# Loading the first operands of a decoder layer in other pieces and from another queue

## The chip, the cores and the metric

The program runs on one core of a Trainium2 chip. The metric is the device time of one execution in microseconds; the number given for a kernel is the median of its runs. The core has five engines that matter here: TensorE (PE, with its weight loads PEld), VectorE (DVE), ScalarE (ACT), GpSimd (POOL) and SyncE (SP), and 16 DMA engines that carry what SP, ACT and POOL issue.

## The reference

One decoder layer on 256 tokens of width 2048, all in float32. One wide input projection feeds two mixers:

```python
proj = h @ w_in[l]
hq, hf, hi, hg, aq, ackv, aiq, aik, aiw, gate_a, gate_b = split_columns(proj, IN_SIZES)
ya = hgrn2_branch(hq, hf, hi, hg, lower_bounds[l], hg_norm_g[l]) @ w_branch_a[l]
yb = dsa_branch(aq, ackv, aiq, aik, aiw, kv_norm_g[l], ...) @ w_branch_b[l]
mix = (jax.nn.sigmoid(gate_a) * ya + jax.nn.sigmoid(gate_b) * yb) @ w_mix_out[l]
h = layer_norm(ALPHA * h + mix, ln1_g[l], ln1_b[l])
h = layer_norm(ALPHA * h + memory_cross_attention(h, mem, ...), ln2_g[l], ln2_b[l])
h = layer_norm(ALPHA * h + peer_ffn(h, w_pq[l], peer_keys[l], peer_u[l], peer_v[l]), ln3_g[l], ln3_b[l])
```

`peer_ffn` picks 128 of 16,384 experts for each token and gathers a row of 2048 from each of two tables for each pick. The change touches only the first projections: the latents (`ackv`), the index keys (`aik`, `aiw`) and the first forget-gate columns (`hf`).

## The kernel before

The 256 tokens are two blocks of 128 (`tb` 0 and 1). A block goes through the trunk (all projections and mixers, the cross-attention, the expert query), and then through the expert rows. The gathers of block 0's expert rows run beside the trunk of block 1.

All weights of the trunk are cut into **units** of 256 output columns: one unit is 128 partitions x 16 k-tiles x 256 columns of float32, 2 MB. `load_order()` lists the units. SP loads them one after another into a **ring of three slots** (`W[0]` to `W[2]`, `load_unit`); a unit that takes a slot for the second time first waits on `proj_done` until TensorE has finished with the unit that was there. The order at the start is `U_CKV` (slot 0), `U_IK` (slot 1), `U_HG` (slot 2), `U_HG+1` (slot 0 again), the constants `C`, `U_HG+2` (slot 1), and so on. In this text the units from `U_HG` on are called HG0, HG1, HG2.

TensorE takes the same order: `latents(0)` is 16 matmuls of 256 columns on `U_CKV`, `index_keys(0)` 16 matmuls of 144 columns on `U_IK`, then `pair(...)` calls of two units each, the first with HG0 and HG1 (32 matmuls of 128 columns each). The trace has two records for each of these matmuls.

The tokens of block 0, transposed, are the tile `xt` (1 MB, a row of 512 bytes for each partition and k-tile). Before, POOL's queue loads `xt` in eight pieces (L655), with the semaphores `x_in`, and SP's queue loads `U_CKV` in eight pieces of two k-tiles (L580), with `w0_in`. TensorE's `first_pieces(k)` waits for both before every second k-tile. `U_IK` and HG0 are loaded whole (L524). After its eight pieces POOL waits for the last one, sets two constants (L657, L658) and issues eight small loads (L659 to L666). SP issues nothing else at the start, and ACT issues no DMA at all.

Of the kernel before, what the change touches and what calls it, by code (L numbers as in the profile page):

```python
# [15 lines left out]
P = 128  # L16
# [3 lines left out]
KT = D // P  # L20
UN = 256
# [19 lines left out]
NE = PEER_HEADS * PK  # L41
BATCH = 4
BATCHES = NE // BATCH
PIECES = 8
QUADS = HEADS // 4
RING = 3
SLOTS = 6
# [23 lines left out]
U_CKV, U_IK = 0, 1  # L71
# [30 lines left out]
def load_order():  # L102

    order = [(0, u) for u in units_of(0) if u < U_PQ] + [(1, U_CKV), (0, U_PQ), (1, U_IK)]
    order += [(0, u) for u in units_of(0) if u > U_PQ]
    return order + [(1, u) for u in units_of(1) if u not in (U_CKV, U_IK)]
# [5 lines left out]

ASIDE = {(0, U_PQ + 2): 0, (0, U_PQ + 3): 1}
APART = (0, U_PQ + 7)
RINGED = [key for key in load_order() if key not in ASIDE and key != APART]
RING_AT = {key: n for n, key in enumerate(RINGED)}

# [156 lines left out]
def trunk_layer(nc, x_tok, x_cols, mem_cols, units, const, hits, rel_bias, lb_logits, hg_norm, ln2_cols, kv_g, ik_g, ik_b,  # L274
# [3 lines left out]
    with ExitStack() as ctx:  # L278
        def sem(name):
            return ctx.enter_context(nc.semaphore(name))  # L280
# [191 lines left out]
            sem(n) for n in ("const_in", "mem_in", "row_in", "rb_in", "rb_out"))  # L472
        norm_rows_in = [sem(f"norm_rows_in{n}") for n in range(TB)]
        ln_in = [sem(f"ln_in{n}") for n in range(TB)]
        x_in = [sem(f"x_in{n}") for n in range(PIECES)]
        w0_in = [sem(f"w0_in{n}") for n in range(PIECES - 1)]
        x1_in = sem("x1_in")
        th_in = [sem(f"th_in{n}") for n in range(2)]
        ukv_in = [sem(f"ukv_in{n}") for n in range(2)]
# [38 lines left out]
        def _(sp):  # L518
# [56 lines left out]


            x_block = x_cols.rearrange("p (k t) -> p k t", k=KT)
            for n in range(PIECES):
                cols = slice(n * 4096 // PIECES, (n + 1) * 4096 // PIECES)
                sp.dma_start(W[0][:, cols], units[U_CKV][:, cols]).then_inc(w_landed[0] if n == PIECES - 1 else w0_in[n], 16)  # L580

            for tb, u in load_order():
                if (tb, u) != (0, U_CKV) and (tb, u) not in ASIDE and (tb, u) != APART:
                    load_unit(tb, u)
                if tb == 0 and u == U_CQ + 6:
                    load_aside(0, U_PQ + 2)
                if tb == 0 and u == U_CO:
                    load_apart(*APART)
                if tb == 0 and u == U_CO + 4:
                    load_aside(0, U_PQ + 3)  # L590
                if tb == 0 and u == U_HG + 1:
                    sp.dma_start(C, const).then_inc(const_in, 16)
                if u == U_GA + 6:

                    sp.wait_ge(ot_ps, QUADS * (tb + 1))
                    for pair in range(2):
                        load_low_rank(tb, pair)
                if u == (sparse_unit("AQ", 1) if tb else sparse_unit("AQ", 0)) + 1:
                    for g in range(2):
                        load_bias(tb, g)  # L600
                if tb == 0 and u in KV_AT[0]:

                    j = KV_AT[0].index(u)
                    sp.wait_ge(kv_ps, j + 1)
                    for pair in range(2 * j + 2, 2 * j + 4):
                        load_low_rank(tb, pair)
                    if j < 2:
                        load_bias(tb, j + 2)
                if tb == 1 and u in KV_AT[1]:

                    pair = 2 + KV_AT[1].index(u)
                    sp.wait_ge(kv_ps, 4 + pair - 1)
                    load_low_rank(tb, pair)
                    load_bias(tb, pair)
                if tb == 0 and u == U_WB + 2:

                    sp.dma_start(xt.rearrange("p (k t) -> p k t", k=KT), x_block[:, :, P:2 * P]).then_inc(x1_in, 16)
                if tb == 0 and u == U_CQ + 2:

                    sp.dma_start(row_kv, kv_g.partition_broadcast(P)).then_inc(norm_rows_in[1], 16)  # L620
                    sp.dma_start(row_ikg, ik_g.partition_broadcast(P)).then_inc(norm_rows_in[1], 16)
                    sp.dma_start(row_ikb, ik_b.partition_broadcast(P)).then_inc(norm_rows_in[1], 16)
                if tb == 1 and u == U_MIX:
                    load_vectors(0)
                if tb == 1 and u == U_MIX + 5:
                    sp.wait_ge(kept_out, 48)
                    for m in range(2):
                        load_kept(m)
                if tb == 1 and u == U_CQ + 4:

                    sp.wait_ge(lnrow_ps, 2)
                    load_vectors(1)
                if tb == 1 and u in (U_CQ + 6, U_CO):
                    load_kept(2 if u < U_CO else 3)
                if u == (U_PQ + 2 if tb else U_PQ):

                    sp.wait_ge(proj_done, computed(tb, U_CO + UPM - 1))
                    sp.dma_start(keys_t, keys_cols).then_inc(keys_in, 16)
# [10 lines left out]

        @block.gpsimd  # L650
        def _(pool):
            x_block = x_cols.rearrange("p (k t) -> p k t", k=KT)
            for n in range(PIECES):
                ks = slice(n * KT // PIECES, (n + 1) * KT // PIECES)
                pool.dma_start(xt.rearrange("p (k t) -> p k t", k=KT)[:, ks, :], x_block[:, ks, 0:P]).then_inc(x_in[n], 16)  # L655
            pool.wait_ge(x_in[PIECES - 1], 16)
            nc.gpsimd.memset(eps_ln, LN_EPS).then_inc(eps_set, 1)  # L657
            nc.gpsimd.memset(eps_rms, RMS_EPS).then_inc(eps_set, 1)  # L658
            pool.dma_start(lbr, lb_logits).then_inc(row_in, 16)  # L659
            pool.dma_start(hgn, hg_norm).then_inc(row_in, 16)  # L660
            pool.dma_start(inside(small, 136, 2 * KT), ln2_cols).then_inc(ln2c_in, 16)
# [64 lines left out]
        def _(pe):  # L726
            mm = nc.tensor.matmul

            def unit(tb, u, step, at, rows, act_t, width=P, halves=(0, 1), ks=range(KT), inputs=None, cols=UN):

                s = STEP[step]
                w, bank = weights(tb, u), PJ[s % 4]
                parts = 2 if not rows or width > P else 1
                for n in [n for n in halves if n < parts]:
                    if n == 0 and ks[0] == 0:
                        if (tb, u) != (0, U_CKV):
                            pe.wait_ge(*weights_in(tb, u))
                        if at == 0 and s >= 4:
                            pe.wait_ge(evac_done, bank_free(s))
                    for k in ks if n == halves[0] else range(KT):  # L740
                        if inputs and n == 0:
                            inputs(k)
                        if rows:
                            lhs = act_t[:, k * width + n * P:k * width + (n + 1) * P]
                            rhs = tile_of(w, k)[:, 0:cols]
                            first = at + n * UN
                        else:
                            lhs = tile_of(w, k)[:, n * P:(n + 1) * P]
                            rhs = act_t[:, k * width:(k + 1) * width]
                            first = at + n * width  # L750
                        ins = mm(bank[:, first:first + rhs.shape[1]], lhs, rhs, start=k == 0, stop=k == KT - 1)  # L751
                    if n == parts - 1 and k == KT - 1:
                        ins.then_inc(proj_done, 1)
# [14 lines left out]
            def unit_ended(tb, u, step, at, act_t):  # L768

                w, s = weights(tb, u), STEP[step]  # L770
                for k in range(BEGUN, KT):
                    ins = mm(PJ[s % 4][:, at:at + UN], act_t[:, k * P:(k + 1) * P], w[:, k * UN:(k + 1) * UN],
                             start=False, stop=k == KT - 1, skip_group_check=True)
                ins.then_inc(proj_done, 1)

            def pair(tb, u, step, rows, act_t, inputs=None):
                unit(tb, u, step, 0, rows, act_t, inputs=inputs)
                unit(tb, u + 1, step, UN, rows, act_t)
# [51 lines left out]
                return nc.tensor.transpose(dst, src, ident)  # L830

            def first_pieces(k):
                if k % (KT // PIECES) == 0:
                    piece = k // (KT // PIECES)
                    pe.wait_ge(x_in[piece], 16)
                    pe.wait_ge(w_landed[0] if piece == PIECES - 1 else w0_in[piece], 16)

            def second_block(k):
                if k == 0:
# [228 lines left out]
                unit(tb, U_CKV, (tb, "S0", 0), 0, True, xt, inputs=second_block if tb else first_pieces)  # L1068

            def index_keys(tb):  # L1070
                unit(tb, U_IK, (tb, "S0", 0), UN, True, xt, cols=IK_COLS)

            def trunk(tb):

# [3 lines left out]
                    index_keys(0)  # L1078
                for j in range(QUADS):
                    for n, name in enumerate(("F", "Q", "I", "G")):  # L1080
                        pair(tb, U_HG + 8 * j + 2 * n, (tb, name, j), name == "I", xt)
                        if j:
                            hg_steps[n](first + j - 1)
                        elif name == "I":
# [173 lines left out]
        def _(act):  # L1258
            chain = Chain(act, act_chain)
            fn = nc.scalar.activation  # L1260

            def mark(ins, s, value):

# [1064 lines left out]
```

## Time and profile before

| | us |
|---|---|
| median of 3 runs | 2970.11 |
| lowest, highest | 2969.86, 2970.15 |
| span of the profiled execution | 2966.0 |
| TensorE busy | 2542.4 (86%) |
| VectorE, GpSimd, ScalarE busy | 1430.7, 833.1, 449.1 |
| bytes moved by DMA | 1088.98 MB, mean 367 GB/s |

The span goes from the first to the last instruction of the profiled execution; the measured time also has what lies around it, 4.1 us here (2970.11 less 2966.0). In the page's row of 40 slices each slice is 74 us: the start, which the change touches, is half of the first slice, so that it has to be read from the queries with a window and not from the page.

### The profile page before, as it was taken

What the parts mean: (1) busy time and instruction counts of PE and PEld (TensorE: products, weight loads), DVE (VectorE), ACT (ScalarE), POOL (GpSimd) and SP (SyncE); (2) the same over time, 40 slices, a digit from 0 to 9 for tenths busy, and PEclk for the clock granted to TensorE, in tenths of its full rate; (3) what the DMA queues carried; (4) which work ended last, traced back from release to release, by engine and by line L of the source; (5) the groups of instructions that cost most, each with busy time, mean ns of one, the idle gap of its engine ahead of it and who ended that gap; (6) DMA issues with size and microseconds to landing.
All of it is one profiled execution on the core that took longest, in us unless ns stands there. A gap on an engine that the chain in (4) does not pass through costs nothing. (4 is left out here: it accounts for less than half of the span.)

```text
span 2966.0 us, 35344 instructions
## 1 busy us (share of the span) xinstructions
PE 2542.4 (86%) x14940; PEld 2099.9 (71%) x14940; DVE 1430.7 (48%) x1841; ACT 449.1 (15%) x981; POOL 833.1 (28%) x551
## 2 busy tenths in 40 slices
PE   8999999999999999999994997689798866665555
PEld 8999998998999899999984886578673322222212
DVE  0124401000241176775447665646658757556666
ACT  1221100121111012111100220011110112111111
POOL 1000000000000033233213433324245565655663
PEclk9999999999999999999997999889899888887887
DMA  8776488877848899999999999999999999999997
GB/s 341 272 296 233 172 327 305 296 298 279 307 168 345 308 373 425 422 405 424 425 425 420 414 422 423 423 409 423 412 374 422 421 422 422 421 421 422 421 422 327
DMA packets 125437, 1088.98 MB, mean 367 GB/s; under 512 B 13640, under 2 KB 20472, under 8 KB 27488
## 3 DMA queue, kind: packets, MB, share of 16 engines
q1 hardware_dynamic: 48448, 533.74, 45.6%
q0 software_dynamic: 76832, 552.99, 45.0%
q8 instruction: 118, 1.93, 0.3%
q14 instruction: 39, 0.32, 0.0%
HBM read 1077.23 MB, written 9.44 MB: 366 GB/s over the span
## 5 line engine op out<-in xcount | busy, mean ns | idle before, releaser
L751 PE MATMUL PS<-arena 128*128 128x128 f32 (+1 forms) x10624 | 1585.0, 311 | 35.7 <-DMA arena<-units 25.4
L751 PEld LDWEIGHTS PS<-arena 128*128 128x128 f32 x10624 | 1471.4, 193 | 136.5 <-DMA arena<-units 29.0
L1752 DVE CUSTOM_DVE_ANT_0 arena<-arena 128x2048 f32<-128x2048 f32 x256 | 586.8, 2292 | 303.8 <-DMA arena<-peer_u,arena 295.2
L1249 PE MATMUL PS<-arena 128*128 128x512 f32 x960 | 513.5, 693 | 244.0 <-DMA arena<-peer_v,arena 225.4
L716 POOL DMA_INDIRECT arena<-peer_u,arena x256 | 419.6, 1639 | 711.5 <-DVE arena L1752 378.9
L1249 PEld LDWEIGHTS PS<-arena 128*128 128x128 f32 x960 | 207.7, 224 | 550.1 <-issue 493.2
L716 POOL DMA_INDIRECT arena<-peer_v,arena x256 | 393.1, 1536 | 497.1 <-DVE arena L1762 157.1
L1762 DVE SCALAR_TENSOR_TENSOR arena<-arena 128x2048 f32<-128x2048 f32 x134 | 315.1, 2352 | 150.2 <-DMA arena<-peer_v,arena 147.3
L1269 ACT ACTIVATE arena<-PS 128x512 f32<-128x512 f32 (+3 forms) x154 | 79.4, 516 | 1131.4 <-PE PS L751 867.9
L784 PE MATMUL PS<-arena 128*128 128x128 f32 x1792 | 202.6, 275 | 3.4 <-DVE arena L1984 3.2
L784 PEld LDWEIGHTS PS<-arena 128*128 128x128 f32 x1792 | 201.3, 192 | 5.1 <-DVE arena L1984 3.6
L830 PE MATMUL PS<-arena 128*128 128x128 f32 x214 | 37.4, 309 | 101.2 <-DVE arena L2150 30.5
L1713 ACT ACTIVATE arena<-arena 128x128 f32<-128x128 f32 x122 | 49.0, 402 | 495.6 <-PE PS L1249 494.9
L830 PEld LDWEIGHTS PS<-arena 128*128 128x128 f32 x214 | 28.8, 159 | 109.0 <-issue 33.1
L683 POOL DMA_DIRECT2D arena<-ln_rows x2 | 1.3, 644 | 363.8 <-DVE arena L2150 363.8
L1973 DVE TENSOR_TENSOR arena<-arena 128x1024 f32<-128x1024 f32 x64 | 78.4, 1225 | 26.1 <-PE PS L784 16.6
L2029 DVE TENSOR_TENSOR arena<-PS,arena 128x512 f32<-128x512 f32 x12 | 8.3, 691 | 130.8 <-PE PS L935 112.3
L2045 DVE SCALAR_TENSOR_TENSOR arena<-arena 128x512 f32<-128x512 f32 x16 | 11.1, 692 | 117.0 <-ACT arena L1269 116.9
L673 POOL DMA_DIRECT2D rb_scratch<-arena x8 | 4.6, 569 | 216.6 <-ACT arena L1269 216.6
L2091 DVE TENSOR_REDUCE arena<-PS 128x1 f32<-128x256 f32 x8 | 3.4, 425 | 101.7 <-PE PS L1028 101.7
L1885 DVE TENSOR_TENSOR arena<-PS,arena 128x512 f32<-128x512 f32 x8 | 5.5, 692 | 96.5 <-ACT arena L1316 96.5
L1923 DVE TENSOR_TENSOR arena<-arena 128x512 f32<-128x512 f32 x8 | 5.5, 693 | 89.3 <-ACT arena L1269 89.2
(210 smaller groups left out, 1244.6 us busy)
## 6 DMA issues: line engine op xcount, KB each, us to landing
arena<-units SPq DMA_DIRECT2D x242, 2048.0 KB, 10.5
arena<-w_ukv SPq DMA_DIRECT2D x16, 512.0 KB, 12.0
arena<-ln_rows POOLq DMA_DIRECT2D x4, 1024.0 KB, 16.0
arena<-peer_u,arena POOLq DMA_INDIRECT x256, 24.0
arena<-peer_v,arena POOLq DMA_INDIRECT x256, 24.2
rb_scratch<-arena POOLq DMA_DIRECT2D x8, 384.0 KB, 9.2
arena<-rb_scratch SPq DMA_DIRECT2D x12, 256.0 KB, 11.1
arena<-units SPq DMA_DIRECT2D x8, 256.0 KB, 6.1
```

The lines of the kernel that those rows point to most:

```text
L716: nc.gpsimd.indirect_dma_start(out=rows[b], out_offset=None, in_=peer_u if kind == "U" else peer_v, in_offset=bass.IndirectOffsetOnAxis(ap ...
L751: ins = mm(bank[:, first:first + rhs.shape[1]], lhs, rhs, start=k == 0, stop=k == KT - 1)
L784: ins = mm(bank[:, 0:P], lhs, rhs, start=start and k == 0, stop=k == KT // 2 - 1, skip_group_check=True)
L830: return nc.tensor.transpose(dst, src, ident)
L1249: ins = mm(Y[c], diag[:, n % 4 * P:(n % 4 + 1) * P], rows[b][:, c * 512:(c + 1) * 512], start=n == first_used[tb], stop=False, skip_group_ ...
L1269: mark(fn(dst, src, how, scale=scale), evac_done, evacuated(tb, name, j))
L1713: mark(fn(diag[:, n % 4 * P:(n % 4 + 1) * P], ident, ACT.Copy, scale=gh), diag_done, n)
L1752: mark(v.tensor_tensor_reduce(rows[b], rows[b], h_tok[tb], 1.0, 0.0, ALU.mult, ALU.add, dots[tb][:, e:e + 1]), dot_done, s + 1)
L1762: mark(v.scalar_tensor_tensor(sums[tb], rows[b], gates[tb][:, e:e + 1], sums[tb], ALU.mult, ALU.add), v_summed, summed_to(s))
L1973: mark(v.tensor_tensor(dst, a, b, how), w_summed, 4 * n + i + 1)
L2029: link(v.tensor_tensor(lg, B[2], biases, ALU.add))
L2045: link(v.scalar_tensor_tensor(cols, cols, ALPHA, yz[j % 2], ALU.mult, ALU.add))
```

## The change

- `xt` is issued by ACT's queue in place of POOL's, in five pieces with bounds at the k-tiles 0, 2, 4, 8, 12, 16 (`PIECES`). ACT issues them before its first table load.
- `U_CKV` is issued by SP in the same five pieces; a row of a piece is 2 KB for the first two, 4 KB for the other three (before: 2 KB for all eight).
- `U_IK` and HG0 are issued in four pieces of four k-tiles (`QUARTERS`, rows of 4 KB; before: whole, rows of 16 KB), with semaphores of their own. TensorE waits for each piece ahead of its first k-tile.
- HG0 is computed k-tile by k-tile, both column halves for each (`first_unit`), where before one half went through all k-tiles and then the other. The number and the size of matmuls are the same.
- POOL sets its two constants first, and waits for the last piece of `xt` before its small loads as before.

```diff
-PIECES = 8
+PIECES = (0, 2, 4, 8, 12, 16)
+QUARTERS = (0, 4, 8, 12, 16)
...
+            def load_in_pieces(u, bounds, landed):
+
+                slot = RING_AT[0, u]
+                for first, end in zip(bounds, bounds[1:]):
+                    cols = slice(first * UN, end * UN)
+                    sp.dma_start(W[slot][:, cols], units[stored_at(u)][:, cols]).then_inc(
+                        w_landed[slot] if end == KT else landed[first], 16)
+
+            load_in_pieces(U_CKV, PIECES, w0_in)
+            load_in_pieces(U_IK, QUARTERS, w1_in)
+            load_in_pieces(U_HG, QUARTERS, w2_in)
...
-                pool.dma_start(xt.rearrange("p (k t) -> p k t", k=KT)[:, ks, :], x_block[:, ks, 0:P]).then_inc(x_in[n], 16)
-            pool.wait_ge(x_in[PIECES - 1], 16)
             nc.gpsimd.memset(eps_ln, LN_EPS).then_inc(eps_set, 1)
             nc.gpsimd.memset(eps_rms, RMS_EPS).then_inc(eps_set, 1)
+            pool.wait_ge(x_in[PIECES[-2]], 16)
...
+            def first_unit():
+
+                bank = bank_of(0, "F", 0)
+                for k in range(KT):
+                    if k in QUARTERS:
+                        pe.wait_ge(w2_in[k] if k in w2_in else w_landed[2], 16)
+                    for n in range(2):
+                        ins = mm(bank[:, n * P:(n + 1) * P], tile_of(W[2], k)[:, n * P:(n + 1) * P], xt[:, k * P:(k + 1) * P],
+                                 start=(k, n) == (0, 0), stop=k == KT - 1, skip_group_check=True)
+                ins.then_inc(proj_done, 1)
...
+            for first, end in zip(PIECES, PIECES[1:]):
+                act.dma_start(xt.rearrange("p (k t) -> p k t", k=KT)[:, first:end, :],
+                              x_block[:, first:end, 0:P]).then_inc(x_in[first], 16)
```

How TensorE's queue stands around the border from `U_CKV` (256 columns) over `U_IK` (144 columns) to HG0 and HG1 (128 columns), with the semaphores that an instruction waits for. Before:

```order
L751 MATMUL PS<-arena 128x256 [waits w_landed0,x_in7]
L751 MATMUL PS<-arena 128x256
L751 MATMUL PS<-arena 128x144 [waits w_landed1]
L751 MATMUL PS<-arena 128x144 x15
L751 MATMUL PS<-arena 128x128 [waits w_landed2]
L751 MATMUL PS<-arena 128x128 x31
L751 MATMUL PS<-arena 128x128 [waits w_landed0]
```

And after, from the first quarter of `U_IK` to HG1:

```order
L759 MATMUL PS<-arena 128x144 [waits w_landed1]
L759 MATMUL PS<-arena 128x144 x3
L791 MATMUL PS<-arena 128x128 [waits w2_in0]
L791 MATMUL PS<-arena 128x128 x7
L791 MATMUL PS<-arena 128x128 [waits w2_in4]
L791 MATMUL PS<-arena 128x128 x7
L791 MATMUL PS<-arena 128x128 [waits w2_in8]
L791 MATMUL PS<-arena 128x128 x7
L791 MATMUL PS<-arena 128x128 [waits w_landed2]
L791 MATMUL PS<-arena 128x128 x7
L759 MATMUL PS<-arena 128x128 [waits w_landed0]
```

HG0's one wait for the whole unit has become four, each with eight matmuls behind it; the wait of HG1 for slot 0 stands where it stood.

The queues that issue the loads. ACT's begins, before:

```order
L1257 UNCONDITIONAL_BRANCH [waits barrier_Pool_Activation_PE_DVE_SP_release]
L1284 ACT_TABLE_LOAD
L1284 ACTIVATE arena<-PS 128x256 [waits proj_done]
```

ACT's after:

```order
L1283 UNCONDITIONAL_BRANCH [waits barrier_Pool_Activation_PE_DVE_SP_release]
L1290 DMA arena<-x_cols 128x2x128 x2
L1290 DMA arena<-x_cols 128x4x128 x3
L1315 ACT_TABLE_LOAD
L1315 ACTIVATE arena<-PS 128x256 [waits proj_done]
```

SP's before, from its first instruction on:

```order
L580 DMA arena<-units 128x512 x8
L524 DMA arena<-units 128x4096 x2
L524 DMA arena<-units 128x4096 [waits proj_done]
L592 DMA arena<-const 128x1424
```

SP's after:

```order
L587 DMA arena<-units 128x512 x2
L587 DMA arena<-units 128x1024 x11
L528 DMA arena<-units 128x4096 [waits proj_done]
L604 DMA arena<-const 128x1424
```

The five loads of `xt` have come ahead of ACT's table load, and SP issues thirteen loads where it issued ten before its first wait. That wait, for slot 0, is HG1's in both.

## Rows read from the trace of the kernel before

**Rows 1.** The page's 40 slices of 74 us: busy tenths of TensorE and the DMA engines.
```profile
PE   8999999999999999999994997689798866665555
...
DMA  8776488877848899999999999999999999999997
```

**Rows 2.** TensorE's waits in the first 100 us: total, times, longest.
```profile
PE PS L751 <- DMA arena<-x_cols: 8.3, 3, 6.7
PE PS L751 <- DMA arena<-units: 0.2, 1, 0.2
```

**Rows 3.** Instructions in order of time, 0 to 60 us: start, duration, what.
```profile
0.75 4.17 SPq L580 DMA_DIRECT2D arena<-units  x8
1.29 5.99 POOL L655 DMA_DIRECT2D arena<-x_cols  x8 [0.84 <-POOLq L2321]
4.96 14.05 SPq L524 DMA_DIRECT2D arena<-units  x3
6.65 7.23 PE L751 MATMUL PS<-arena 128*128 128x256 f32 x24 [6.65 <-DMA arena<-x_cols]
14.39 1.13 PE L751 MATMUL PS<-arena 128*128 128x256 f32 x4 [0.50 <-DMA arena<-x_cols]
16.68 6.82 PE L751 MATMUL PS<-arena 128*128 128x256 f32 x36 [1.16 <-DMA arena<-x_cols]
...
23.71 36.62 PE L751 MATMUL PS<-arena 128*128 128x128 f32 x292 [0.21 <-DMA arena<-units]
```

**Rows 4.** SP's issues, 24 to 40 us, same columns: HG3, released by HG0's end.
```profile
31.16 7.47 SPq L524 DMA_DIRECT2D arena<-units  x2
```

**Rows 5.** Issue to landing: HG1 (issued at 18.68) and HG2 (23.53), each alone.
```profile
DMA to landing us min/median/max: 11.6/11.6/11.6
...
DMA to landing us min/median/max: 13.1/13.1/13.1
```

**Rows 6.** Stretches: length, busy by engine, granted clock, DMA share, GB/s.
```profile
0.00:12.00 12.00, 5.35 (x17) 4.00 (x18) 0.00 (x0) 1.28 (x1) 6.19 (x12) 1.00 0.84 265
2.00:4.00 2.00, 0.00 (x0) 0.00 (x0) 0.00 (x0) 0.03 (x1) 2.00 (x4) 1.00 0.83 242
4.00:10.00 6.00, 3.35 (x8) 2.39 (x9) 0.00 (x0) 0.00 (x0) 3.28 (x5) 1.00 1.01 324
10.00:12.00 2.00, 2.00 (x11) 1.61 (x10) 0.00 (x0) 0.00 (x0) 0.00 (x0) 1.00 1.10 352
12.00:22.00 10.00, 8.34 (x39) 6.61 (x38) 0.00 (x0) 0.00 (x0) 4.30 (x10) 0.83 1.01 422
...
16.00:18.00 2.00, 1.32 (x3) 1.08 (x4) 0.00 (x0) 0.00 (x0) 1.32 (x5) 0.70 1.02 434
18.00:20.00 2.00, 2.00 (x8) 1.53 (x7) 0.00 (x0) 0.00 (x0) 2.00 (x5) 0.50 1.04 442
20.00:22.00 2.00, 2.00 (x18) 2.00 (x17) 0.00 (x0) 0.00 (x0) 0.99 (x2) 0.94 0.96 389
```

**Rows 7.** Issue durations of the eight pieces on SP's and on POOL's queue.
```profile
L580 SPq DMA_DIRECT2D arena<-units x8: 392/432/667, 0.7 to 4.3; - x8
...
L655 POOL DMA_DIRECT2D arena<-x_cols x8: 752/786/905, 1.3 to 6.5; - x8
```

**Rows 8.** DMA packets: 475 to 476 us (4 KB rows); 696 to 698 us (512 B).
```profile
DMA packets 112, 0.41 MB, mean 414 GB/s; under 512 B 11, under 2 KB 11, under 8 KB 112
...
DMA packets 1140, 0.58 MB, mean 291 GB/s; under 512 B 2, under 2 KB 1140, under 8 KB 1140
```

**Rows 9.** DMA queues, packets, MB, share: 8 to 12 us, then 1890 to 1900 us.
```profile
q1 hardware_dynamic: 363, 0.77, 56.7%
q0 software_dynamic: 243, 0.67, 50.2%
...
q1 hardware_dynamic: 202, 2.79, 65.7%
q0 software_dynamic: 208, 1.52, 36.1%
```

More of the change, by code:

```diff
@@ L114 @@
 APART = (0, U_PQ + 7)
+PIECEWISE = ((0, U_CKV), (0, U_IK), (0, U_HG))
 RINGED = [key for key in load_order() if key not in ASIDE and key != APART]
@@ L474, in trunk_layer @@
         ln_in = [sem(f"ln_in{n}") for n in range(TB)]
-        x_in = [sem(f"x_in{n}") for n in range(PIECES)]
-        w0_in = [sem(f"w0_in{n}") for n in range(PIECES - 1)]
+        x_in = {k: sem(f"x_in{k}") for k in PIECES[:-1]}
+        w0_in = {k: sem(f"w0_in{k}") for k in PIECES[:-2]}
+        w1_in = {k: sem(f"w1_in{k}") for k in QUARTERS[:-2]}
+        w2_in = {k: sem(f"w2_in{k}") for k in QUARTERS[:-2]}
         x1_in = sem("x1_in")
@@ L577, in _ @@
             x_block = x_cols.rearrange("p (k t) -> p k t", k=KT)
-            for n in range(PIECES):
-                cols = slice(n * 4096 // PIECES, (n + 1) * 4096 // PIECES)
-                sp.dma_start(W[0][:, cols], units[U_CKV][:, cols]).then_inc(w_landed[0] if n == PIECES - 1 else w0_in[n], 16)
+            def load_in_pieces(u, bounds, landed):
[7 more added lines that the diff above has]
+            load_in_pieces(U_HG, QUARTERS, w2_in)
             for tb, u in load_order():
-                if (tb, u) != (0, U_CKV) and (tb, u) not in ASIDE and (tb, u) != APART:
+                if (tb, u) not in PIECEWISE and (tb, u) not in ASIDE and (tb, u) != APART:
                     load_unit(tb, u)
@@ L651, in _ @@
         def _(pool):
-            x_block = x_cols.rearrange("p (k t) -> p k t", k=KT)
-            for n in range(PIECES):
-                ks = slice(n * KT // PIECES, (n + 1) * KT // PIECES)
-                pool.dma_start(xt.rearrange("p (k t) -> p k t", k=KT)[:, ks, :], x_block[:, ks, 0:P]).then_inc(x_in[n], 16)
-            pool.wait_ge(x_in[PIECES - 1], 16)
             nc.gpsimd.memset(eps_ln, LN_EPS).then_inc(eps_set, 1)
             nc.gpsimd.memset(eps_rms, RMS_EPS).then_inc(eps_set, 1)
+            pool.wait_ge(x_in[PIECES[-2]], 16)
             pool.dma_start(lbr, lb_logits).then_inc(row_in, 16)
@@ L735, in unit @@
                     if n == 0 and ks[0] == 0:
-                        if (tb, u) != (0, U_CKV):
+                        if (tb, u) not in PIECEWISE:
                             pe.wait_ge(*weights_in(tb, u))
@@ L832, in first_pieces, with index_pieces @@
             def first_pieces(k):
[L833 to L836, printed above, removed]
+                if k in x_in:
+                    pe.wait_ge(x_in[k], 16)
+                    pe.wait_ge(w0_in[k] if k in w0_in else w_landed[0], 16)
+            def index_pieces(k):
+                if k in QUARTERS:
+                    pe.wait_ge(w1_in[k] if k in w1_in else w_landed[1], 16)
             def second_block(k):
@@ L1070, in index_keys @@
             def index_keys(tb):
-                unit(tb, U_IK, (tb, "S0", 0), UN, True, xt, cols=IK_COLS)
+                unit(tb, U_IK, (tb, "S0", 0), UN, True, xt, cols=IK_COLS, inputs=None if tb else index_pieces)
             def trunk(tb):
@@ L1080, in trunk @@
                     for n, name in enumerate(("F", "Q", "I", "G")):
-                        pair(tb, U_HG + 8 * j + 2 * n, (tb, name, j), name == "I", xt)
+                        if (tb, j, n) == (0, 0, 0):
+                            first_unit()
+                            unit(0, U_HG + 1, (0, "F", 0), UN, False, xt)
+                        else:
+                            pair(tb, U_HG + 8 * j + 2 * n, (tb, name, j), name == "I", xt)
                         if j:
@@ L1260, in _ @@
             fn = nc.scalar.activation
+            x_block = x_cols.rearrange("p (k t) -> p k t", k=KT)
+            for first, end in zip(PIECES, PIECES[1:]):
+                act.dma_start(xt.rearrange("p (k t) -> p k t", k=KT)[:, first:end, :],
+                              x_block[:, first:end, 0:P]).then_inc(x_in[first], 16)
             def mark(ins, s, value):
```

## The prediction

> **What bounds the kernel now.** I read the page's 40 slices first, to see what a microsecond at the start is worth at the end. TensorE is 90% busy or more in nearly every slice up to the 21st, and the DMA engines are saturated from the 15th slice to the last but one [rows 1]. So TensorE sets the pace first; then a fixed amount of expert rows and weights goes through full DMA engines, and that stretch begins when TensorE has come far enough. A microsecond that TensorE gains at 30 us should therefore arrive whole at the end, and none is multiplied. TensorE's waits say where any can be gained: in the first 100 us it waits 8.5 us, 8.3 of them for pieces of `xt` [rows 2].
>
> The order in time gives the stages. TensorE starts at 6.65 when the first piece of `xt` is there, waits 0.50 and 1.16 us for later pieces, and gets the last at 16.68. `U_IK` is done at 23.5, HG0 starts at 23.71 and from there TensorE runs without a gap [rows 3]. SP issues HG3 into HG0's slot at 31.16, so HG0 ended at about 31.1; two issues span 7.47 us less one issue of 0.33, so a unit takes TensorE 7.1 to 7.4 us [rows 4]. The waits themselves are only half of what is lost: after the gaps the granted clock is 0.70 and then 0.50 (1.2 GHz in place of 2.4) from 16 to 20 us, and 0.94 again in 20 to 22 [rows 6].
>
> Now the supply. The DMA share is 0.83 in 2 to 4 us and 1 or more in each stretch after it but one (0.96) [rows 6]: the start is bound by DMA too. HG1 was issued at 18.68 and landed 11.6 us later, at 30.3; HG2 was issued at 23.53 and landed at 36.6 [rows 5]. TensorE wanted HG1 at 31.1 and HG2 at about 38.3. **HG1 was only 0.8 us early.** That is the point on which the forecast turns: however soon HG0 is finished, HG1 can't be used before it has landed.
>
> **The change part by part.**
>
> Pieces of `U_IK` and HG0. Before, HG0 could start when all of it was there, and ended 7.4 us later. With quarters TensorE can follow the data: the last quarter has eight matmuls, a quarter of 7.1 us, 1.8. If the tokens come early enough, the data of `U_IK` comes behind `U_CKV` from about 11 us on, a quarter (0.52 MB) every 1.3 us at some 410 GB/s. A quarter of `U_IK` is 1 us of TensorE at the full clock, one of HG0 1.8, so HG0 is bound by TensorE: it would start near 19 and end near 26. That is 5 us ahead of 31.1, and 3 to 4 us ahead of what HG1 will allow, so it is also the cover for small losses here: new waits, a first stretch at half clock. The new waits are seven, on landed data or data that is coming; behind each stand four or eight matmuls and nobody else's work. The order of `first_unit` has the same 32 matmuls, cost 0.
>
> Rows of 4 KB. They are as good as longer ones: 475 to 476 us, nearly all 4 KB rows, moved 414 GB/s [rows 8], and the stretch from 12 to 22 us, mostly whole units, 422 [rows 6]. So cutting `U_IK` and HG0 costs the DMA nothing. Where the rows were 2 KB it gains: the first 12 us at a mean of 265 GB/s are 3.18 MB [rows 6], just `xt` and `U_CKV` (3.15 MB), at 242 to 352 GB/s. Three quarters of `U_CKV`, 1.57 MB, move to 4 KB: at some 310 GB/s before (324 in 4 to 10 us) it took 5.1 us, at 410 it takes 3.8, a gain of 1.3. Against this `xt` on a hardware queue goes in packets of 512 bytes, at 291 GB/s when alone [rows 8], where POOL's went at 0.67 MB in 50.2% of 4 us, 334 GB/s [rows 9]: 3.6 us against 3.1, a loss of 0.5. The net is 0.8 us. It could be 0 (the low rate of 2 to 4 us is that of a start, and stays) or 2 (the DMA share of 0.83 fills up as well).
>
> The step to ACT's queue. POOL takes 0.79 us to issue a piece, eight in 5.99 us, and the first lands 5.3 us or so after its issue; SP's take 0.43 [rows 3, 7]. ACT's five should take 0.4 to 1.0 each, so all `xt` is issued by about 4 us in place of 7.3. ACT's table load (1.3 us) slips behind them; its first other work waits for `U_IK`, 10 us later, which hides it. POOL's small loads wait for the last of `xt` as before and come earlier if it does; they move some 0.4 MB ahead of HG1, which they did before as well. SP issues thirteen loads, 13 x 0.43 to 0.52 = 5.6 to 6.8 us, and its wait for slot 0 comes much later: nothing. HG1 is then issued at `U_CKV`'s end, near 13 in place of 18.68, but it queues behind HG0, so this moves nothing while the DMA engines are full, which they are.
>
> The sum. HG0 ends near 26, HG1 lands at 30.3 - 0.8 = 29.5 and is started then, against 31.1: a gain of **1.6 us**. HG2 lands near 35.8 and is wanted at 29.5 + 7.2 = 36.7, so it doesn't eat more; HG3 has more room still. The span would be 2966.0 - 1.6 = 2964.4, and with the 4.1 us around it the time **2968.5**. The bounds of the DMA term (0 and 2) give 0.8 and 2.8 us, 2969.3 and 2967.3.
>
> **The rivals.**
>
> *The tokens starve* (slower). `xt` is now 2048 packets of 512 bytes on a queue beside SP's, 128 for each of the 16 DMA engines. How does an engine share its time between two queues? From 1890 to 1900 us the two queues moved 202 and 208 packets, of 16 KB and 8 KB mostly: packet for packet, and not byte for byte [rows 9]. Were that so here, each packet of 512 bytes would wait behind one of 2 or 4 KB. SP's packets at the start are 16 for each engine in the two small pieces, 24 in the other three, 32 in `U_IK` and 32 in HG0: 104 in all, fewer than 128. The last of `xt` would come behind all of HG0. All those bytes are 7.3 MB, which was reached at 22 us before (3.18 MB and 10 us at 422 GB/s [rows 6]); less 0.8, plus 1 to 2 us until it is seen, `xt` lands at 22 to 23 and not at 16.7. Before, HG0 ended 14.4 us after the last piece; now four k-tiles stand behind it and not two (+0.9 at half clock), and HG0 doesn't have to wait for its data (-0.4). That gives 37 to 38: 6 to 7 us late, 2976.4. It decides from the point where the last of `xt` lands after about 16.5: each microsecond beyond is one lost. Against it: from 8 to 12 us, with both queues loaded, the engines gave each half of their time (56.7% and 50.2%) and twice as many packets to SP's [rows 9]; and if descriptors of both queues are made in the order of issue, the tokens, issued by 4 us, stand in front of `U_IK`. A milder case, `xt` landing at 16 to 19, ends between a gain of 1 and a loss of 3 us.
>
> The Trainium skill ("DMA: Bandwidth & Descriptors", on queues, rings and completion order) states that rule: an engine goes round the queues packet by packet. The trace agrees in 1890 to 1900 us and not in 8 to 12.
>
> *The full gain* (faster). HG1 lands early enough not to hold HG0's end at 26 up: 5 us, 2965.1. For that the same bytes would have to land by 26 in place of 30.3; between 12 and 22 us they moved 422 GB/s at a share of 1.01 [rows 6]. I keep it for gains of 3 to 5.
>
> *The pieces leave TensorE at the low clock.* TensorE follows data with gaps, and after gaps of 0.50 and 1.16 us it was granted 0.50 [rows 6]. At half clock `U_IK` takes 7.7 us, so then it has no gaps and gets its clock back, as it did within 4 us before. That costs 2 to 4 us, against a cover of 3 to 4: inside the forecast's bounds, the gain falls to 0 at worst. The Trainium skill ("TensorE: Matmul & The Clock Gate", on oscillation) describes such a loss, at each k-tile; by that HG0 too would run at half clock, 7 us longer. Rows 6 show the clock back at 0.94 with TensorE busy, so I don't follow it.
>
> **How the numbers follow.** Forecast (gain of 0.5 to 3 us): 0.54. Milder case (2969 to 2973): 0.12. Starved tokens (2975 to 2978): 0.26. Gains of 3 to 6: 0.06; beyond: 0.02. The packet counts speak for starving and the time shares of 8 to 12 us, which are of this very stretch, against it; hence 0.26. A measurement of this kernel tells 0.2%, 5.9 us, from no change. Only beyond-6 gains are faster by that: 0.02. Starving is 5 to 8 us, more than 5.9 in some six of ten: 0.16. Within 0.2%: 0.82. The range goes from 2966.5 to 2976.5: it leaves out gains over 3.6 (0.05) and the worse half of starving (0.13).
>
> **What would show it.** Right: last wait for `xt` ends by 15 us; SP issues HG1 before 16; TensorE waits for HG1, after HG0's end, until 29 to 30; then no gap to 100 us, and HG3 issued near 27. Each step fails on its own row: the DMA term if GB/s in 4 to 10 us stays near 310; the clock if it is 0.50 beyond 20 us. Starving shows as waits for `x_cols` beyond 17 us and the issue of HG1 beyond 20. The argument is wrong altogether if HG0's gain at 40 us isn't seen at 1000, for I take TensorE's lead to pass to the end unchanged.

## The result, and the profile after

The changed kernel is slower: 2978.18 us (median of 7 runs, 2974.53 to 2981.0) against 2970.11 (7 runs, 2967.06 to 2971.94), a ratio of 1.0023 with a 95% interval of 1.0014 to 1.0032. The forecast was 2968.5, within 0.2% of before, with a range up to 2976.5. A second comparison gave the same: 1.0024 (1.0013 to 1.0034).

The order in time of the changed kernel, 0 to 60 us, where [rows 3] stood for before (start, duration, what, and what ended the wait ahead of it):

```profile
0.75 6.77 SPq L587 DMA_DIRECT2D arena<-units  x13
...
4.66 4.13 PE L759 MATMUL PS<-arena 128*128 128x256 f32 x8 [4.66 <-DMA arena<-x_cols]
11.82 3.78 PE L759 MATMUL PS<-arena 128*128 128x256 f32 x8 [3.03 <-DMA arena<-x_cols]
17.53 3.69 PE L759 MATMUL PS<-arena 128*128 128x256 f32 x8 [1.93 <-DMA arena<-x_cols]
22.45 5.92 PE L759 MATMUL PS<-arena 128*128 128x256 f32 x40 [1.24 <-DMA arena<-x_cols]
22.70 0.72 POOL L667 DMA_DIRECT2D arena<-lb_logits  x1 [21.83 <-DMA arena<-x_cols]
...
24.48 0.33 SPq L528 DMA_DIRECT2D arena<-units  x1
...
28.20 7.31 PE L791 MATMUL PS<-arena 128*128 128x128 f32 x64
...
35.35 24.90 PE L759 MATMUL PS<-arena 128*128 128x128 f32 x207
```

TensorE starts 2 us sooner than before (4.66 against 6.65), and then waits for the tokens again and again: the last piece is there at 22.45, where it was there at 16.68 [rows 3]. HG0 runs from 28.20 without a gap and HG1 follows at 35.35; before, HG0 ended at 31.1 [rows 4]. The start is 4.2 us late. All waits of the first 100 us are now for `x_cols`, against 8.3 us in [rows 2]:

```profile
PE PS L759 <- DMA arena<-x_cols: 10.9, 4, 4.7
```

The packets say why. The DMA queues of the changed kernel from 8 to 20 us (packets, MB, share; q1 is SP's queue, q10 ACT's):

```profile
q1 hardware_dynamic: 1139, 4.15, 88.2%
q10 hardware_dynamic: 1092, 0.54, 15.9%
```

That is one packet for one packet, 1139 to 1092, and in bytes 8 to 1. (Each count holds some packets of 4 bytes: 1012 of SP's are rows of 4 KB and 1057 of ACT's are rows of 512 bytes.) And when the weights in the queue are used up, nothing is left to load, because HG1's slot is not free yet. The stretches of 22 to 24 us and after (columns as in [rows 6]):

```profile
16.00:22.00 6.00, 3.69 (x8) 2.53 (x8) 0.00 (x0) 0.00 (x0) 0.00 (x0) 1.00 1.00 380
22.00:24.00 2.00, 1.55 (x7) 1.40 (x8) 0.00 (x0) 0.00 (x0) 1.29 (x3) 1.00 0.00 0
```

### The profile page after: what moved, and what is told of

It reads as the page before. It is cut to its first block and busy times, and to the rows that moved or that the text cites. A ratio compares the mean times of both kernels' runs of the same rounds, so it can differ in the third digit from the quotient of the medians.

```text
span 2976.4 us, 35341 instructions
## 1 busy us (share of the span) xinstructions
PE 2545.9 (86%) x14940; PEld 2102.6 (71%) x14940; DVE 1430.9 (48%) x1841; ACT 449.0 (15%) x981; POOL 818.3 (27%) x543
## 5 line engine op out<-in xcount | busy, mean ns | idle before, releaser
L724 POOL DMA_INDIRECT arena<-peer_u,arena x256 | 405.9, 1585 | 709.0 <-DVE arena L1783 381.1
## 6 DMA issues: line engine op xcount, KB each, us to landing
arena<-ln_rows POOLq DMA_DIRECT2D x4, 1024.0 KB, 15.9
```

Of the source, the lines that this page charges most:

```text
L724: nc.gpsimd.indirect_dma_start(out=rows[b], out_offset=None, in_=peer_u if kind == "U" else peer_v, in_offset=bass.IndirectOffsetOnAxis(ap ...
```

## The experiments

Single runs of one kernel differ by up to 9 us on these chips (33 runs of the kernel before: 2968.76 to 2977.98), so that eleven runs give a ratio to about 0.0009, 2.7 us. The start of a run can be read more closely from its trace, and most verdicts below rest on that.

**A part alone: the tokens on ACT's queue in the kernel before.**

```diff
-                pool.dma_start(xt...[:, ks, :], x_block[:, ks, 0:P]).then_inc(x_in[n], 16)
+                act.dma_start(xt...[:, ks, :], x_block[:, ks, 0:P]).then_inc(x_in[n], 16)
```

> The kernel before with one part of the change alone: the eight pieces of xt are issued by ACT's queue in place of POOL's; U_IK and HG0 stay whole, U_CKV stays in eight pieces. Theory (alternation: a DMA engine takes one packet of each queue in turn, so that 128 packets of 512 bytes for each engine lose against SP's long ones): SP has only 64+8+8 = 80 packets for each engine, so the last of xt again comes behind HG0, at 20 to 23 us, HG0 ends at 35 to 37 (before 31.1), and the time is 4 to 9 us above before. Rival (the cutting of U_IK and HG0 into rows of 4 KB is what delays the tokens): xt lands by 14, HG0 ends by 31, and the time is that of before or 1 us less.

Measured: 2978.18 us, ratio 1.0022 (1.0013 to 1.0031): this one edit brings all of the loss. Its order in time, from the pieces at 11 us to HG2's issue at the end of `U_IK`, and below it its queues from 10 to 18 us:

```profile
11.18 1.13 PE L747 MATMUL PS<-arena 128*128 128x256 f32 x4 [0.68 <-DMA arena<-x_cols]
...
18.27 2.07 PE L747 MATMUL PS<-arena 128*128 128x256 f32 x4 [5.96 <-DMA arena<-x_cols]
...
22.39 27.82 PE L747 MATMUL PS<-arena 128*128 128x256 f32 x212 [2.04 <-DMA arena<-x_cols]
...
31.03 14.62 SPq L524 DMA_DIRECT2D arena<-units  x3
```

```profile
q1 hardware_dynamic: 338, 3.28, 98.7%
q10 hardware_dynamic: 333, 0.16, 7.3%
```

338 packets to 333, and in bytes 20 to 1, since most of SP's are now whole rows of 16 KB. The last piece is there at 22.39, as in the changed kernel, though SP had only 80 packets for each engine: the bytes ahead of the last token are the same. After the wait of 5.96 us the clock fell, which it did not in the changed kernel:

```profile
18.00:28.00 10.00, 7.69 (x21) 6.07 (x22) 0.53 (x3) 0.00 (x0) 4.49 (x10) 0.51 0.51 158
```

At a clock of 0.51 `U_IK` ended at 31.03 and HG0 7.1 us later, at 38.2: 7 us behind before, the 6 to 7 us at which the prediction had priced starved tokens.

**The change with POOL issuing the tokens.**

```diff
-                act.dma_start(xt...[:, first:end, :], x_block[:, first:end, 0:P]).then_inc(x_in[first], 16)
+                pool.dma_start(xt...[:, first:end, :], x_block[:, first:end, 0:P]).then_inc(x_in[first], 16)
```

> The changed kernel with xt issued by POOL again, in the five pieces of the change; everything else as changed. POOL's packets hold several rows of 512 bytes (2.7 KB each on the mean in 8 to 12 us of before), so alternation gives them their share. Theory (alternation): the last of xt lands at 14 to 17 us, HG0 ends at 26 to 29, HG1 lands at 29 to 30 and TensorE waits for it; the time is 1 to 2 us below before. Rival (the pieces themselves cost): as slow as the changed kernel, 5 to 8 us above before.

Measured: 2973.06 us, 1.0003 (0.9994 to 1.0012). The loss is gone and no gain is there. Its order in time:

```profile
9.53 12.06 PE L764 MATMUL PS<-arena 128*128 128x256 f32 x60 [0.71 <-DMA arena<-x_cols]
...
21.42 7.31 PE L796 MATMUL PS<-arena 128*128 128x128 f32 x64
...
31.54 18.69 PE L764 MATMUL PS<-arena 128*128 128x128 f32 x165 [2.81 <-DMA arena<-units]
```

HG0 ended at 28.7, 2.4 us before 31.1. But TensorE waited 2.81 us for HG1 and started it at 31.54, not at 29.5: later than before. The expectation was right on the tokens (POOL, which waits for the last of them, went on at 14.52) and wrong on the landing of HG1.

**The tokens on SP's own queue.**

```diff
                 for first, end in zip(bounds, bounds[1:]):
+                    if u == U_CKV:
+                        sp.dma_start(xt...[:, first:end, :], x_block[:, first:end, 0:P]).then_inc(x_in[first], 16)
                     cols = slice(first * UN, end * UN)
```

> The changed kernel with each piece of xt issued by SP's own queue, just ahead of the piece of U_CKV that it goes with; ACT and POOL issue none. In one queue the order of issue is the order of the packets. Theory (alternation between queues is the cause): xt and U_CKV are both there by 11 to 13 us, HG0 ends at 26 to 28, TensorE waits for HG1 until 29 to 30, and the time is 1.5 to 2.5 us below before: what the forecast said. Rival (packets of 512 bytes on a hardware queue are slow in themselves, wherever they stand): the last of xt lands after 15 us and the time isn't below before.

Measured: 2972.53 us, 0.9998 (0.9989 to 1.0007).

```profile
12.71 0.72 POOL L670 DMA_DIRECT2D arena<-lb_logits  x1 [11.84 <-DMA arena<-x_cols]
...
22.75 7.41 PE L794 MATMUL PS<-arena 128*128 128x128 f32 x64 [2.35 <-DMA arena<-units]
...
31.48 18.69 PE L762 MATMUL PS<-arena 128*128 128x128 f32 x165 [1.32 <-DMA arena<-units]
```

POOL, which waits for the last token, goes on at 12.71: packets of 512 bytes in the same queue as the weights don't starve. The rival, that such packets are slow wherever they stand, falls. The rest of the expectation didn't come: TensorE waited 2.35 us for the first quarter of HG0, HG0 ended at 30.2 and not at 26 to 28, and HG1 again came at 31.48.

**As many packets against as many: `U_CKV` in rows of 1 KB.** The tokens stay on ACT's queue.

```diff
-            load_in_pieces(U_CKV, PIECES, w0_in)
+            for k in range(KT):
+                begun = max(first for first in PIECES if first <= k)
+                sp.dma_start(W[0][:, k * UN:(k + 1) * UN], units[U_CKV][:, k * UN:(k + 1) * UN]).then_inc(
+                    w_landed[0] if k == KT - 1 else w0_in[begun], 16)
```

> The changed kernel, xt still on ACT's queue and SP never held, but U_CKV is loaded in 16 pieces of one k-tile, rows of 1 KB: 128 packets for each engine, as many as xt has, in place of 40. Alternation by packets: xt and U_CKV advance together and both are in by 11 to 14 us; HG0 ends by 30, and the time is within 2 us of before. If engines shared their time by bytes or by time and not by packets, the width of SP's rows would not matter: the last of xt would stay at 20 us or more, and the time at 5 to 8 us above before.

Measured: 2972.0 us, 0.9996 (0.9987 to 1.0005). The order in time, and the queues from 2 to 9 us:

```profile
10.24 0.72 POOL L670 DMA_DIRECT2D arena<-lb_logits  x1 [9.37 <-DMA arena<-x_cols]
10.78 11.06 PE L762 MATMUL PS<-arena 128*128 128x256 f32 x56 [1.20 <-DMA arena<-units]
...
30.83 19.36 PE L762 MATMUL PS<-arena 128*128 128x128 f32 x171 [1.78 <-DMA arena<-units]
```

```profile
q10 hardware_dynamic: 2119, 1.05, 52.8%
q1 hardware_dynamic: 1104, 1.01, 48.0%
```

Rows of 1 KB for `U_CKV`, with queue, order and bytes unchanged, moved the last token from 22.5 to 10.2 us, and the loss was gone. The edit also has SP issue sixteen loads in place of five, and they last until 8.9 us. But SP's queue was not short of packets: a piece landed 5.3 us after its issue (median from 2 to 9 us), with a new one issued every 0.5 us. ACT's queue is not slow by itself. In this stretch it even got two packets to SP's one, as many bytes and as much time. So one packet for one packet holds where 512 bytes stand beside 4 or 16 KB, and not beside 1 KB, where the two queues moved equal bytes; which rule covers both, these runs don't settle.

**SP held until the tokens are in.**

```diff
             load_in_pieces(U_CKV, PIECES, w0_in)
+            sp.wait_ge(x_in[PIECES[-2]], 16)
             load_in_pieces(U_IK, QUARTERS, w1_in)
```

> The changed kernel, xt still on ACT's queue, but SP issues U_IK only after the last piece of xt has landed. Alternation: xt now has only the 40 packets of U_CKV for each engine beside it and runs alone afterwards; the last piece lands at 11 to 14 us in place of 22.5. SP's queue then stands idle for some 2 us, U_IK and HG0 land later by that than with xt on SP's queue, HG0 ends at 29 to 32, and the time is within 2 us of before. Rival (ACT's queue is slow by itself): the last piece lands after 17 us although nothing else is loaded.

Measured: 2974.06 us, 1.0008 (0.9999 to 1.0017). POOL, which waits for the last token as in the others, goes on at 13.23, so the tokens were in as expected. The hold left the DMA engines empty for 2 us:

```profile
12.00:14.00 2.00, 2.00 (x6) 1.62 (x5) 0.00 (x0) 0.00 (x0) 0.77 (x2) 1.00 0.09 19
...
25.84 7.41 PE L792 MATMUL PS<-arena 128*128 128x128 f32 x64
...
35.22 15.01 PE L760 MATMUL PS<-arena 128*128 128x128 f32 x132 [1.97 <-DMA arena<-units]
```

HG0 ended at 33.2, later than the 29 to 32 expected, and HG1 was waited for until 35.22: a hole in the supply at 12 us is found again at 35.

**Why HG1 came at 31.5: whole units again, tokens on SP's queue.** `U_IK` and HG0 go through `load_unit` and `pair` as before; nothing else differs from the kernel with the tokens on SP's queue.

> Tokens on SP's queue as in the kernel that had them there before, but U_IK and HG0 are loaded whole again (rows of 16 KB, 8 packets for each engine and unit in place of 32). It asks why HG1 landed at 31.5 us there and not at 29.5. If the rows of 4 KB cost (the stretch from 16 to 22 us moved 363 GB/s with them and 421 in the kernel before), 16 to 22 us comes back to 400 to 430 GB/s, HG1 lands at 29.5 to 30.7 and HG0, used whole, ends at 30.3 to 31.3; HG1 is then started 0 to 1 us earlier than before. If the row's width is innocent, 16 to 22 us stays below 385 GB/s and HG1 is started at 31.5 or later. The time can't tell these: within 2 us of before in either.

Measured: 2973.68 us, 1.0007 (0.9998 to 1.0016). The stretches 0 to 12 and 16 to 22 us, with quarters (the kernel before this one that had the tokens on SP's queue), and then with whole units:

```profile
0.00:12.00 12.00, 5.90 (x17) 4.13 (x18) 0.00 (x0) 1.28 (x1) 0.34 (x6) 1.00 0.80 255
16.00:22.00 6.00, 4.24 (x31) 3.60 (x29) 0.95 (x5) 1.46 (x6) 1.14 (x3) 1.00 1.03 363
```

```profile
0.00:12.00 12.00, 5.80 (x17) 3.98 (x18) 0.00 (x0) 1.28 (x1) 0.34 (x6) 1.00 0.82 257
16.00:22.00 6.00, 3.16 (x25) 3.17 (x26) 0.53 (x3) 0.00 (x0) 1.21 (x3) 1.00 1.01 414
```

With rows of 16 KB the stretch from 16 to 22 us moves 414 GB/s, with rows of 4 KB 363, at the same full share. HG1 was issued at 15.9 and landed 14.1 us later, at 30.0, as expected of rows that cost.

But the width is only part of this, because POOL's eight small loads fall into the same 6 us. The queues from 16 to 22 us (q0 is POOL's), with quarters and then with whole units:

```profile
q1 hardware_dynamic: 500, 1.84, 81.0%
q0 software_dynamic: 259, 0.35, 22.1%
```

```profile
q1 hardware_dynamic: 160, 2.33, 93.5%
q0 software_dynamic: 133, 0.16, 7.4%
```

And from 12 to 16 us, before POOL's packets come, with quarters and with whole units:

```profile
12.00:16.00 4.00, 3.86 (x20) 3.14 (x19) 0.00 (x0) 0.00 (x0) 3.29 (x6) 1.00 1.03 410
12.00:16.00 4.00, 3.68 (x16) 2.59 (x15) 0.00 (x0) 0.00 (x0) 3.21 (x6) 1.00 1.05 444
```

By themselves rows of 4 KB moved 410 GB/s and rows of mostly 16 KB 444. In the later stretch POOL's queue took 22.1% of the engines' time beside the short rows and 7.4% beside the long ones. At 93.5% in place of 81.0% SP's queue would have moved some 2.12 MB in quarters (an estimate from these rows), so more than half of what it was short of, 0.28 of 0.49 MB, is the time that it gave up. From 12 to 30 us the two kernels moved 401 and 410 GB/s, a difference of 0.16 MB or 0.4 us. That doesn't explain all of HG1's 1.5 us, and what does stays open: rows of 4 KB without POOL's loads beside them were not run.

HG0, used whole, started at 24.64 after a wait of 1.61 us and ended at 32.1, later than the 30.3 to 31.3 expected, so that nothing was gained.

**The version that these point to.** Tokens on SP's queue, `U_IK` whole, HG0 in two halves, and POOL's loads of norm rows held until HG1 is in:

```diff
-QUARTERS = (0, 4, 8, 12, 16)
+QUARTERS = (0, 8, 16)
...
-            load_in_pieces(U_IK, QUARTERS, w1_in)
+            load_unit(0, U_IK)
...
+            pool.wait_ge(w_landed[0], 32)
             pool.dma_start(row_kv, kv_g.partition_broadcast(P)).then_inc(norm_rows_in[0], 16)
```

> The version that the experiments point to: tokens on SP's queue ahead of their pieces of U_CKV, U_IK whole, HG0 in two halves (rows of 8 KB), and POOL's five loads of norm rows and bias tables (0.3 MB of short rows) held until HG1 has landed. HG0 should end at 27 to 29.5, HG1 land at 28.5 to 30, and HG1 be started 1.5 to 2.5 us earlier than in the kernel before (31.1 and 30.7 in its two profiles); the mean of the runs 1 to 2.5 us below before, which eleven runs can hardly tell from nothing. If the late norm rows hold up VectorE and ScalarE (their rows land at 35 us or later, the first gates are evacuated at 38), the gain is gone and the first evacuation for F comes after 38 us.

Measured: 2971.91 us, 0.9998 (0.9989 to 1.0006): no better than before. Its order in time and the clock from 18 to 24 us:

```profile
18.68 7.19 PE L763 MATMUL PS<-arena 128*128 128x144 f32 x32 [2.99 <-DMA arena<-units]
...
28.87 0.54 POOL L674 DMA_DIRECT2D arena<-kv_g  x1 [14.43 <-DMA arena<-units]
...
32.85 27.43 PE L763 MATMUL PS<-arena 128*128 128x128 f32 x219
```

```profile
18.00:24.00 6.00, 5.32 (x22) 5.32 (x23) 0.53 (x3) 0.00 (x0) 0.00 (x0) 0.50 1.04 434
```

TensorE waited 2.99 us for the whole `U_IK`, and this time the clock fell to 0.50 behind the wait: `U_IK` took 7.19 us. In the kernel with both units whole the same wait (2.98 us) was followed by 4.19 us at the full clock. HG1 was there by 28.87, when POOL's held loads went on, 1.1 us sooner than in the kernel with both units whole, and TensorE no longer waited for it. But 3 us went to the clock, so that HG1 was started at 32.85, 1.7 us later than before. Even without that fall the expected 1.5 to 2.5 us would not have come: `U_IK` in 4.19 us and HG0 in 7.3 from 18.68 on end at 30.2, 0.9 us ahead of 31.1 (an estimate from these rows).

**The second loss.** In the first pair of profiles the changed kernel is 4.6 us late at 2100 us and 10 at the end. Three runs ask whether that is more than scatter.

```diff
+            for n in range(LATER):
+                nc.gpsimd.memset(acc, 0.0).then_inc(held, 1)
+                pool.wait_ge(held, n + 1)
```

> The kernel before, started later as a whole: POOL sets a tile of 2048 columns three times, and SP's first load and POOL's first piece of xt wait for that; some 4 to 6 us, the exact delay to be read as the start of HG0. The changed kernel was 4.2 us late at 35 us, 4.6 at 2108 us, and 8 to 10 at the end. Theory (a late start as such brings the second loss, in the stretch from 2108 to 2200 us, because the trunk then stands otherwise to the gathers): the end is later by the delay and 3 us more. Rival (the second loss is scatter of single executions, or belongs to the change): the end is later by the delay alone, within 1 us.

> The kernel before against itself: what two sets of runs of one program differ by. Expected: the ratio is 1 within 0.0009, single runs spread by 6 us or more. In its profile the issue of the second keys load (2103.8 us in the first profile) stays within 1 us, or within 4 us if the clock at the start falls otherwise; if the wait for the layer norm (19.8 us in the first profile) comes out above 21 us here, that wait scatters by itself.

> The changed kernel as it is, beside the kernel before on the same chip, for a second profile and eleven more runs. If the 8 us of the first comparison are more than the 4 to 5 us of the start, the difference of the means is again above 6 and the second loss shows again in the profile between 2108 and 2200 us (the wait of TensorE for the layer norm above 22 us, before 19.8). If the second loss was scatter of single executions, the difference of the means comes nearer 5 and the wait lies anywhere between 19 and 23 us.

TensorE's wait for block 1's layer norm, in the two profiles of before and then in the two of the changed kernel:

```profile
2123.20 3.42 PE L830 MATMUL PS<-arena 128*128 128x128 f32 x16 [19.81 <-DVE arena L2074]
```

```profile
2126.23 3.64 PE L830 MATMUL PS<-arena 128*128 128x128 f32 x16 [19.18 <-DVE arena L2074]
```

```profile
2131.16 3.65 PE L849 MATMUL PS<-arena 128*128 128x128 f32 x16 [23.20 <-DVE arena L2105]
```

```profile
2129.16 3.65 PE L849 MATMUL PS<-arena 128*128 128x128 f32 x16 [20.40 <-DVE arena L2105]
```

The first pair differs by 8.0 us here, the second by 2.9. The first profile of before was an early one and the first of the changed kernel a late one; the wait of 23.20 us came down to 20.40 in the same program, and the kernel with both units whole, no faster and no slower than before, had 22.34. The start itself is steady: POOL's load of the memory, released by an evacuation near 160 us, is issued at 161.0 and 160.8 before, and at 165.4 and 166.2 after. So 4.4 to 5.4 us are shown to come from the start, by traces. The times say 1.0023 and 1.0024, 6.8 to 7.1 us, with intervals from 4 to 10: they hold the 5 us and don't ask for more.

The late start of the kernel before gave no more than its delay: its memory load was issued at 167.4, 6.5 us late (5.5 from the delay, the rest in the start, where the clock fell to 0.52), and the ratio was 1.0013 (1.0004 to 1.0022), 3.9 us (1 to 6.5). The theory that lateness brings a second loss is not borne out. That both ratios lie 1.4 to 2.7 us above the 4.4 to 5.4 us of the start stays open; it is within their intervals.

The changed kernel's second profile, against itself, ended its start at nearly the same place (HG1 at 36.23 against 35.35). Before against itself was 0.9998 (0.9989 to 1.0007), with a wait that stayed near 19 us and an issue of the keys at 2107.5 where it had been 2103.8: a scatter of 3.7 us in one program, by 2100 us.

## Why the prediction was wrong

**What held.** The start is bound by DMA, and a microsecond there arrives at the end once and not several times: in eight variants the memory load was issued 0 to 7 us late, and this delay lies within the interval of the time or, in two of them, at its upper edge. That HG1's landing limits the gain was right, and the experiments with the tokens in time show it: a wait of 2.81 us for HG1 with POOL's queue and 1.32 with SP's, with HG0 done before 31.1 in both. That it would come at 29.5 was not. The full gain of 5 us was rightly kept small. The quarters let TensorE follow the data; HG0 took 7.3 us and its reordering cost nothing.

**The step that failed.** It is the landing of the tokens. The forecast took them to be there by 15 us, since they were issued by 4, and HG0 to end near 26; they were there at 22.45 and HG0 ended at 35.35. The mechanism stood in the prediction as a rival with a chance of 0.26. The rival was worked out as it happened: `xt` there at 22 to 23 (22.45), all of HG0's bytes ahead of it, more than 16.5 being the point from which it decides. What spoke against it in the prediction were the 8 to 12 us of [rows 9], where the engines gave POOL's queue half of their time with fewer packets. The prediction read twice as many for SP's; the rows have 363 to 243, one and a half times. They also count packets of 4 bytes: in the trace 320 rows, nearly all of 2 KB, stand beside 163 packets of 4 KB. So the queue that the prediction took for the tokens' had the longer packets there, and its equal time was nothing that packets of 512 bytes could count on beside 4 KB. The 202 and 208 packets of 8 and 16 KB, in the same rows, were the case with unlike sizes and should have been given the weight: what a short packet gets must be read where sizes differ. The second doubt, that descriptors are served in the order of issue, was refuted by the part alone: ACT had issued all its pieces by 5.4 us, SP's first whole unit was issued at 5.14, and the last token was still behind all of HG0.

The Trainium skill's rule ("DMA: Bandwidth & Descriptors", on queues, rings and completion order: an engine goes round its queues packet by packet) was cited there and was the right one for this case: 1139 to 1092 and 338 to 333 packets agree with it; the 2119 to 1104 beside rows of 1 KB don't, as counts.

**Terms that were mis-sized.** The starved case was put at 6 to 7 us, with 14.4 us from the last piece to HG0's end as before, which has a stretch at half clock in it. The changed kernel kept the full clock through waits of 1.2 to 3.0 us, and needed 12.9: it lost 4.2 at the start. The part alone, with the clock down, lost 7. Yet the median came out at 2978.18, over the 2976.4 of the rival and the end of the range; the range cut off the worse half of the very case that happened, and took no account of how far the median of a few runs scatters (the medians of the two comparisons lie 8.1 and 6.1 us apart). The 4.1 us between span and median also were not what lies around the span: in the profiled run of the changed kernel it is 2978.18 - 2976.4 = 1.8. By that the profile of before was of a run some 2.3 us quicker than the median.

**A gain that would not have come.** The steps under the forecast's 1.6 us fail even where the tokens don't starve. HG0 was to start near 19 and end near 26; in quarters, with the tokens in time and SP not held, it started at 21.4 to 22.8 and ended at 28.7 to 30.2, so that more than half of its lead of 5 us was gone. The 0.8 us from longer rows of `U_CKV` isn't there: the first 12 us moved 255 to 268 GB/s in the variants with the tokens in time, 265 before [rows 6]. And rows of 4 KB did cost something. By themselves they moved 410 GB/s, near the 414 that the prediction read in [rows 8], but rows of mostly 16 KB moved 444 in the same stretch; and beside them POOL's small loads took 22.1% of the engines' time and not 7.4%, a price that the prediction didn't have. HG1 was started at 31.5 with POOL's queue and with SP's, 30.8 with rows of 1 KB, and not at 29.5; in the two profiles of before it was at 31.1 and 30.7. None of these variants shows a gain, though a gain of 1.6 us is too small for their times to exclude.

## What to carry to other kernels

Before a load is moved to a second hardware queue, count packets, not bytes: short rows (512 bytes) beside long ones (4 to 16 KB) get one packet for one, and the small transfer that everything waits for comes last. Put what is needed together on one queue in the order of need, or give both sides rows of like size. And ask which load becomes late next: with the ring of three full of data on its way, no cutting of pieces brought the fourth unit much sooner, and shorter rows also left more of the engines' time to whatever else was being loaded.

## What the runs showed of the hardware

- Two queues of the same 16 DMA engines moved 1139 and 1092 packets of mostly 4 KB and 512 bytes in 12 us, and 338 and 333 of mostly 16 KB and 512 bytes in 8 us. With rows of 1 KB against 512 bytes the shorter had 2119 to 1104, and both the same bytes.
- Rows of 4 KB alone in a stream of weights moved 410 GB/s where rows of mostly 16 KB moved 444, both at a share just over 1. With small loads of another queue beside them it was 363 against 414, and that other queue took 22.1% of the engines' time against 7.4%.
- The clock behind like waits is not the same from run to run: after 2.98 us of waiting it stayed at 1.00, after 2.99 us it was 0.50 for the next 6 us. A term of 3 us hangs on that and can't be read from one profile.
